# Moving two modulation panels from between the heads of a cross attention to behind its output panel

**Profiler page.** How to read it: one execution, slowest core, us unless ns; L and a number is a source line. 1 busy time by engine, 2 the same in 40 slices (tenths; PEclk the granted TensorE clock), 3 DMA queues, 4 the chain that set the end, 5 groups by cost and what they waited for, 6 DMA issues and landing times.

```text
span 1494.5 us, 22670 instructions
## 1 busy us (share of the span) xinstructions
PE 1376.5 (92%) x8222; PEld 852.2 (57%) x8223; DVE 622.2 (42%) x1330; ACT 453.9 (30%) x784; POOL 410.3 (27%) x190
## 2 busy tenths in 40 slices
PE   7999997799999999997889999899998979999985
PEld 6886775444444488774334444398876834444432
DVE  5598543522221253446342333387015253333324
ACT  4554433221111245543111121245435321111110
POOL 6892652100000067050000000179945500000000
PEclk9999999999999999999999999999999989999997
DMA  7664566899999974419699999785525499899951
GB/s 283 222 190 170 190 220 247 339 423 428 428 429 429 399 278 173 170 57 391 260 385 389 421 429 428 305 313 203 197 90 225 149 397 407 368 426 429 428 205 58
DMA packets 89597, 447.62 MB, mean 300 GB/s; under 512 B 7804, under 2 KB 9768, under 8 KB 70952
## 3 DMA queue, kind: packets, MB, share of 16 engines
q1 hardware_dynamic: 85856, 445.87, 75.0%
q10 hardware_dynamic: 3656, 0.57, 0.3%
HBM read 445.38 MB, written 1.05 MB: 299 GB/s over the span
## 4 chain that ended last, share of the span: by engine, by line
PE 78%; DVE 10%; issue 3%; POOL 3%; DMA 3%; ACT 2%; DVEq 0%; SPq 0%; ACTq 0%; POOLq 0%
PE ps L415 72%; POOL WLO L2411 2%; PE ps L849 2%; PE ps L889 1%; PE ps L870 1%; DMA ring_hi<-in_ada_w 1%; DVE Z L1869 1%; DVE Z L1857 1%; DVE Z L1870 1%; DVE Z L1868 1%; DMA ring_lo<-in_w_ckv 1%; ACT WHI L1278 1%; DMA ring_lo<-in_w_out 1%; DMA ring_lo<-in_ret_w_in 1%; POOL RS L2380 1%
## 5 line engine op out<-in xcount | busy, mean ns | idle before, releaser
L2411 POOL TENSOR_TENSOR WLO<-ring_lo,WHI 128x1024 fp32r<-128x1024 f32 (+1 forms) x154 | 379.3, 2485 | 699.4 <-ACT WHI L1278 697.6
L415 PE MATMUL ps<-ring_hi,Z 128*64 128x512 f32 x1248 | 281.1, 600 | 5.4 <-DVE Z L2105 3.0
L415 PE MATMUL ps<-ring_lo,Z 128*64 128x512 f32 x1152 | 265.1, 610 | 10.6 <-issue 8.4
L1278 ACT ACTIVATE WHI<-ring_lo 128x1024 fp32r<-128x1024 f32 (+1 forms) x160 | 165.6, 1049 | 210.5 <-PE ps L415 175.2
L415 PEld LDWEIGHTS ps<-ring_hi,Z 128*64 128x64 f32 x1248 | 87.9, 138 | 174.4 <-issue 167.9
L415 PEld LDWEIGHTS ps<-ring_lo,Z 128*64 128x64 f32 x1152 | 83.7, 140 | 166.6 <-issue 166.2
L2108 DVE TENSOR_TENSOR Z<-ps,Z 64x512 f32<-64x512 f32 x50 | 34.7, 695 | 303.6 <-ACT Z L1469 301.9
L415 PE MATMUL ps<-WHI,HTH 128*128 128x512 f32 x320 | 127.1, 397 | 7.2 <-POOL WLO L2411 3.2
L1469 ACT ACTIVATE Z<-ps 64x512 f32<-64x512 f32 x50 | 29.5, 590 | 322.5 <-PE ps L415 322.5
L415 PE MATMUL ps<-WLO,HTH 128*128 128x512 f32 x320 | 125.6, 392 | 0.0
L415 PE MATMUL ps<-WHI,HTL 128*128 128x512 f32 x320 | 125.5, 392 | 0.0
(11 more groups left out here) (293 smaller groups left out, 1925.5 us busy)
## 6 DMA issues: line engine op xcount, KB each, us to landing
ring_lo<-in_ada_w SPq DMA_DIRECT2D x22, 2048.0 KB, 9.1
ring_lo<-in_moe_w_gate SPq DMA_DIRECT2D x16, 2048.0 KB, 10.1
ring_lo<-in_moe_w_up SPq DMA_DIRECT2D x16, 2048.0 KB, 14.4
ring_lo<-in_moe_w_down SPq DMA_DIRECT2D x16, 2048.0 KB, 13.2
ring_hi<-in_moe_w_gate SPq DMA_DIRECT2D x16, 2048.0 KB, 10.1
ring_hi<-in_moe_w_up SPq DMA_DIRECT2D x16, 2048.0 KB, 15.0
ring_hi<-in_moe_w_down SPq DMA_DIRECT2D x16, 2048.0 KB, 12.3
ring_lo<-in_ret_w_in SPq DMA_DIRECT2D x12, 2048.0 KB, 8.0
```

The lines of the kernel that those rows point to most:

```text
L415: return nc.tensor.matmul(o, l, r, start=start, stop=stop, skip_group_check=True)
L1278: nc.scalar.activation(WHI[:, q, 0:size], slot(r)[:, q * size:(q + 1) * size], Copy).then_inc(S("hi_split"), 1)
L2411: nc.gpsimd.tensor_tensor(WLO[:, q, 0:size], slot(r)[:, q * size:(q + 1) * size], WHI[:, q, 0:size].bitcast(F32), ALU.subtract).then_inc(S ...
```

**Starting point.**

- time, median of 3 runs: 1495.75 us (1485.64 to 1497.39)
- span of the profiled execution: 1494.5 us
- TensorE busy: 1376.5 us (92%)
- VectorE, ScalarE, GpSimd busy: 622.2, 453.9, 410.3 us
- chain that ended last, TensorE's share: 78%
- read from memory: 445.38 MB, 299 GB/s over the span

**Computes.**

```python
def memory_cross_attention(h, mem_n, w_cq, w_ckv, w_co):
    ...
    s = jnp.einsum('bshd,bmhd->bhsm', q, k, preferred_element_type=jnp.float32) * (X_HEAD_DIM ** -0.5)
    p = jax.nn.softmax(s, axis=-1).astype(v.dtype)
    o = jnp.einsum('bhsm,bmhd->bshd', p, v).reshape(B, S, X_WIDTH)
    return o @ w_co

def adaln_params(c, w, b):
    m = jax.nn.silu(c) @ w + b
    shift, scale, gate = jnp.split(m, 3, axis=-1)
    return shift[:, None, :], scale[:, None, :], gate[:, None, :]
...
        x = x + memory_cross_attention(rms_norm(x, g_cross[l]), rms_norm(mem, g_mem[l]),
                                       w_cq[l], w_ckv[l], w_co[l])
        x = x + hierarchical_moe(rms_norm(x, g_moe[l]), ...)
```

**Change tried.** Panels 6 and 7 stand behind the output weights in the stream, no longer ahead of them (6) and behind them (7). TensorE multiplies them behind the output panel and no longer before it turns the third head's probabilities, and ScalarE copies their result behind the attention.

```diff
-    ADA_AFTER = {("in", "gb1"): (0, 1), ("w_out", 0): (2, 3), ("cq", 0): (4, 5, 6), ("co", 0): (7, 8, 9),
+    ADA_AFTER = {("in", "gb1"): (0, 1), ("w_out", 0): (2, 3), ("cq", 0): (4, 5), ("co", 0): (6, 7, 8, 9),
...
         attention("c", 4, lambda h: CQT[:, h, :], lambda h: MKT[:, h, :],
-                  lambda h, c: MVV[:, c, h * P:(h + 1) * P], False, {}, {2: 6})
+                  lambda h, c: MVV[:, c, h * P:(h + 1) * P], False, {})
         out_project("co", 1, 0, lambda c: read(pe, ("c", "v", c)))
+        ada_block(6)
         ada_block(8)
...
-        attention("c", 4, X_SCALE, {}, ("co", 0), {2: 6})
+        attention("c", 4, X_SCALE, {}, ("co", 0))
+        ada_copy_both(6)
         ada_copy_both(8)
         rows_high(0, 0)
```

**Outcome.** The kernel needs nearly the same time, 0.42% more.

Over 20 runs each the changed kernel takes 1500.16 us (1489.58 to 1505.56) and the kernel before 1493.44 us (1483.97 to 1497.39). The ratio is 1.0042, with a 95% interval of 1.0026 to 1.0057: slower by 6.3 us, between 3.9 and 8.5 (the medians themselves lie 6.7 us apart). The base of the prediction, 1495.75 us, was the median of three runs.

The account below looks back on a forecast made before the run. The prediction took TensorE's program order to bound this stretch: -10.0 + 3.6 + 6.7 + 2.9 = +3.2 us, 0.2% of the time. It forecast 1499 us, with a range of 1488 to 1503.

Parts of the forecast that it names:

- the time won in the attention: End of the attention: output panel begins near 245.8 in place of 255.87, without idle time and slow block; 10 us won.
- the wait: Behind the moved block: panel 9's load starts near 260.6, lands after at least 6.6 us; TensorE idles about 6.7 us.
- the price of the lower clock: Last block, behind the wait for panel 9: takes 6.55 instead of 3.64 us, 2.9 us more.
- moved block behind the output panel: TensorE behind the output panel: the moved block costs 3.64 us there, +3.6 us in the sum.
- The last head would be normalised near 242.1: End of the attention: turning that head, its values and their splitting need some 3.7 us more, until the output panel.
- the 5.31 us gap: Kernel before, between the attention's heads: TensorE idle until the second panel landed, then a block of 6.55 us at clock 0.55.
- The expert stage and its loads follow the end of that block: Behind the last block: the expert stage and its loads move with that block's end; no size of its own.
- The strongest way to the other side: Panel 9's wait mostly covered, clock holds, only 3.6 of the 10 us paid back: 1489.4 us; no separate chance given.

**Why the prediction was right.**

The kernel was forecast as a little slower, +3.2 us and 1499 us. It is 6.3 us slower (3.9 to 8.5) at 1500.16 us. The direction and the mechanism held; two terms were too kind, the time won in the attention by 0.8 us and the wait by 1.3, and the price of the lower clock was too high by 0.6. That the forecast time lies 1.2 us from the measured one is partly luck: its base, 1495.75 us from three runs, was 2.3 us above the 1493.44 us of 20 runs, and its change 3.1 us below the measured 6.3, and the two errors nearly cancel.

The main cause: weights are loaded in a fixed order into a ring of three places, and a load waits until what lay in its place has been read. In the new order the last modulation panel, 9, takes panel 6's place, and that place is read only when the moved block (panels 6 and 7) has been computed behind the output panel, at 261.25 us. Panel 9's load is issued then and lands 7.9 us later, so TensorE stands still for 8.01 us. With panel 9's load left out, panel 8 multiplied in its place and all else as changed, the kernel took 1482.79 us, 0.58% less than before (0.36 to 0.79%) (its trace shows 4.6 us of that in this stretch); with the moved block put ahead of the output panel and every load kept, the wait fell to 1.49 us and the ratio to before from 1.0042 to 0.9991.

Term by term, from the traces of the kernels before and after, up to the turning of the norm's rows for the first expert stage:

| term | forecast | measured |
|---|---|---|
| attention shortened (start of the output panel) | -10.0 us | -9.2 us |
| moved block behind the output panel | +3.6 us | +3.66 us |
| wait for panel 9 | +6.7 us | +8.01 us |
| last block at the lower clock | +2.9 us | +2.3 us |
| sum | +3.2 us | +4.8 us |

- "The last head would be normalised near 242.1": it was normalised at 242.64 (241.76 + 0.88). The attention won 9.2 us (from the first turning of its probabilities to the output panel, 20.50 us before and 11.30 after), and the output panel began 3.86 us behind that normalising where the forecast had 3.7. The forecast left out that the output weights, landing earlier, also bring GpSimd's splits forward into the softmax, where one small VectorE instruction then took 2.33 in place of 0.17 us (last section); how much of the missing 0.8 us that is, no run separates.
- "A landing takes at least 6.6 us, so TensorE idles about 6.7 us": this was the mis-sized term. 6.6 us is the shortest landing of any load in the ring's lower places; a modulation panel's shortest is 7.8 us in either trace, panel 9's own was 7.9, and the wait was 8.01.
- "The clock falls as it did after the 5.31 us gap": it did, to a granted 0.60 in the last block, which took 5.96 us in place of 3.66. With matmuls put into the wait the same block ran at 1.00 in 3.66 us. The Trainium skill, page "TensorE: Matmul & The Clock Gate", section "What's actually happening", says that an idle array is clocked at 1.2 GHz by default and that activity brings 2.4 GHz back. Both traces agree: with 1.2 GHz at 0.50 and 2.4 GHz at 1.00, the granted clock was 0.91 over the idle 5.31 us and 0.55 in the block behind it before, 0.65 over the idle 8.01 us and 0.60 in the last block after.
- "The expert stage and its loads follow the end of that block": they do. The first expert's loads are issued 0.06 us behind the last block (275.28 after 275.22), and its weights are multiplied 4.7 us later than before, counted from the attention's first turning.
- The strongest way to the other side was that panel 9's wait is covered and 6.4 us are won. The two kernels in which the wait is gone or nearly gone (panel 9 not loaded; moved block ahead of the output panel) show something like it in their traces: the rows are turned 4.6 and 5.4 us sooner than before. With all loads in place the time itself doesn't show it: the ratio to before is 0.9991 (0.9962 to 1.0021).

One thing the forecast did not see: the order of the stream is a cause by itself. With the new order of loads and TensorE's old program the kernel is slower by 0.49% (0.24 to 0.73%) too, since panel 8 then waits for the split of the output weights, in whose place it lies, and panel 9 stands behind it in the queue. With the old order of loads and the new program it is slower by 0.80% (0.48 to 1.12%), since both panels then wait for the moved block (13.55 us idle). Each half of the change makes the last panel late in its own way, so neither half alone explains the loss; the late last panel does.

What stays open: the traces of before and after differ by 4.8 us up to the experts and by 4.2 us over the span, the medians by more, 6.7 us. The interval (3.9 to 8.5 us) holds all of these, and single executions of either kernel differ by 13 to 16 us; the remainder isn't placed. How little one execution says shows behind the stretch (last section): in the last 330 us, where all these kernels run the same instructions, the profiled executions of the seven kernels differ by up to 8 us.

**What to carry to other kernels.**

When work that frees a buffer is moved later, follow that buffer to its next tenant and ask when that load can now start: here 9.2 us won between the heads were lost to one panel whose load had run while the output panel was computed and now had to wait for the moved block behind it. In a queue that issues in order, look also at the load that stands ahead of it. And take a landing from loads of the same size and kind, not from the minimum of a mixed group.

**What the runs showed of the hardware.**

A VectorE instruction on 128x2 elements took as long as the GpSimd instruction beside it. Timeline of the changed kernel, VectorE, then ScalarE, then GpSimd (start, length):

```profile
232.82 0.17 DVE L1894 TENSOR_SCALAR SX<-SX 128x2 f32<-128x2 f32 x1
...
237.55 2.33 DVE L1894 TENSOR_SCALAR SX<-SX 128x2 f32<-128x2 f32 x1
239.80 0.15 DVE L1901 RECIPROCAL SX<-SX 128x2 f32<-128x2 f32 x1
...
238.14 0.21 ACT L1392 ACTIVATION_READ_ACCUMULATOR ps<-ps,SX 128x1 f32 x1
...
237.52 4.70 POOL L2413 TENSOR_TENSOR WLO<-ring_lo,WHI 128x1024 fp32r<-128x1024 f32 x2 [12.29 <-ACT WHI L1279]
```

The same line takes 0.17 us with GpSimd idle and, for the fourth head, 2.33 us when it starts 0.03 us behind a GpSimd split of 2.35 us (4.70 for two), and both end near 239.88. The reciprocal that starts at 239.80 needs exponentials that were done at 238.35: about 1.4 us of the softmax. In the kernel before, where GpSimd's first split starts only later, the fourth head's instruction takes 0.17 us (VectorE, GpSimd):

```profile
237.72 0.17 DVE L1892 TENSOR_SCALAR SX<-SX 128x2 f32<-128x2 f32 x1
...
239.74 4.69 POOL L2411 TENSOR_TENSOR WLO<-ring_lo,WHI 128x1024 fp32r<-128x1024 f32 x2 [14.35 <-ACT WHI L1278]
```

So it is in all seven traces: 0.17 us in the two with the old order of loads, 2.33 to 2.34 us in the five with the new one, where the split starts 0.03 to 0.05 us ahead of it. The Trainium skill, page "SBUF — State Buffer", section "Who interferes with whom", says that VectorE shares one pair of ports with GpSimd in its modes that use two ports, which `tensor_scalar` can enter where its operands allow it, and that whoever issues first holds the pair for the whole instruction while the other "fully blocks". The 2.33 us agree; which mode the instruction ran in, no run shows.

The matmuls put into the wait to keep TensorE at work, 16 of 512 columns in f32, left 32 records and took 13.93 us at a granted clock of 1.00, 0.87 us each.

The spread between runs goes loosely with the granted clock. Of the changed kernel's 20 runs the two shortest, 1489.58 and 1489.86 us, had a mean granted clock of 0.978 and 0.975, and the three longest, 1504.39 to 1505.56 us, 0.971 to 0.972; but 1496.4 us went with 0.977. How far a clock change is cause or consequence of the waits, the runs do not tell.

Part of the spread between the profiled executions lies behind the last two modulation panels. Their issue in the kernel before and in the one without panel 9:

```profile
1159.75 11.25 SPq L1163 DMA_DIRECT2D ring_lo<-in_ada_w  x2
...
1152.39 11.25 SPq L1166 DMA_DIRECT2D ring_lo<-in_ada_w  x2
```

From there to the end of the span it is 334.8 us (to 1494.5) and 328.0 us (to 1480.4). Five of the seven traces take 333.4 to 335.7 us, and two, the one without panel 9 and the one with matmuls put into the wait, 328.0 and 327.5; the change touches nothing there, and no run shows what decides it.
